# Differential attention: maps joined by the ratio of their sums, and modulation matmuls in four parts

## The chip, the cores and the metric

The kernel runs on one core of a Trainium2 chip. The metric is the device time of one execution in microseconds; lower is better. Before the change three runs took 1021.5, 1021.72 and 1024.05 us, a median of 1021.72.

## What is computed

One inference step of a backbone with two layers over 384 tokens (128 context, 256 latent) of 1024 channels. Layer 0 mixes tokens by grouped-query attention, layer 1 by differential attention; behind each stands a top-2 mixture of 16 experts. Each sub-layer is scaled, shifted and gated by a modulation vector, SiLU(cond) times a 1024 x 6144 matrix per layer. What the change touches is the second attention, cut to its core:

```python
def diff_attention(q, k, v, lam):          # 8 heads, 2 maps each
    sc = jnp.einsum('bqhmd,bkhmd->bhmqk', qb, k) * scale
    p = jax.nn.softmax(sc, axis=-1)
    a = p[:, :, 0] - lam * p[:, :, 1]
    return jnp.einsum('bhqk,bkhe->bqhe', a, v)

def b_finish(o, g_sub, lam_init, w_o):
    o = rms_norm(o, g_sub) * (1.0 - lam_init)   # over the 128 channels of a head
    return o.reshape(b, s, D_MODEL) @ w_o

m = jax.nn.silu(cvec) @ w_mod[l] + b_mod[l]      # modulation: shift, scale, gate, twice
```

Context tokens see 128 keys (a narrow step below), latent tokens 384 (a wide step). Everything is float32.

## The kernel before

Each engine runs its own instruction list, written out by hand; semaphores order them. Tokens lie in three tiles of 128 rows, t = 0 (context), 1 and 2 (latent). Both attentions are one loop of 24 steps plus 3, step i being (t, pair): in layer 0 two heads, in layer 1 the two maps of one head. Steps 0 to 7 are narrow, 8 to 23 wide.

In step i TensorE does four things in this order (`attention`, L734): `scores` of step i (two matmuls with 64 rows each, into banks 0 to 3 by turns, L698), `turn_p` of step i-2 (transposes of the map in 128-column blocks, L713), in some steps a whole modulation slot (`mod_slot`, L567 to L581), and `times_v` of step i-3 (L731, into bank 6). VectorE takes the row maximum of step i (L1188), finishes the map of step i-1 (`after_exp`), and copies the output of step i-3 from bank 6 (`take_o`). ScalarE copies the turned map of i-2 to SBUF (L1813) and takes the exponentials of step i, with their row sums by the accumulator (L1802).

In layer 1 `after_exp` turns two rows of exponentials into one map: the reciprocals of both sums (L1202), the second times -lambda (L1203), the first map scaled by its reciprocal (L1204), and the second scaled and added (L1205). `take_o` is a plain copy there (L1227). ScalarE then squares each head's 128 columns with an accumulated sum (`square_o`, L1820). At step 19 (`SUB_AT`) VectorE makes the variances of the first 16 heads, ScalarE their square roots (a load of its function table there and one back), and in steps 20 to 26 VectorE scales 16 heads one by one with the gain g_sub (L1244). The last 8 follow the loop, between the copies of the turned outputs (`oT_even` L1271 on VectorE, `oT_odd` L1851 on ScalarE) that feed the output projection (L644).

A modulation slot multiplies SiLU(cond), 32 columns wide, with a 1024 x 512 block of w_mod: 8 row blocks times 4 column groups, 64 matmul instructions of 128 columns (L579), into bank 7; ScalarE copies the result (`take_mod`, L1745) before the next slot may begin. Nine slots stand in the first attention, at steps 0, 3, ... 24, eight in the second, at steps 1, 4, ... 22 (`MOD_WITHIN`). Slot (1,j) is block j of layer 1. Their weights are loaded by SP's queue in the order of a list, each into a ring slot that an earlier use must have freed: the second output projection block waits for slot (1,8), and blocks (1,10) and (1,11) are queued behind it. POOL stores the finished modulation and loads its rows for the gates.

Of the kernel before, what the change touches and what calls it, by code (L numbers as in the profile page):

```python
# [9 lines left out]
ALU = mybir.AluOpType  # L10
# [59 lines left out]
def params(i):  # L70
# [8 lines left out]
    c[:, C_SUB:C_LAM] = i["g_sub_b"][0]  # L79
# [33 lines left out]
def hybrid_step_kernel(nc, t_):  # L113
# [10 lines left out]
    with ExitStack() as ctx:  # L124
# [71 lines left out]
        gsub = cf[:, C_SUB:C_LAM]  # L196
# [32 lines left out]
        sqo = work[:, W_SQ:W_SQ + 2 * P].rearrange("p (a b) -> p a b", a=2)  # L229
# [303 lines left out]
        SUB_AT = 19  # L533
        SUB_HEADS = {20: (0, 3), 21: (3, 6), 22: (6, 8), 23: (8, 10), 24: (10, 12), 25: (12, 14), 26: (14, 16)}
# [29 lines left out]
        def _(pe):  # L564
# [5 lines left out]
            def mod_slot(l, j):  # L570

                s = slot_ready("mod", l, j)
                if l == 0 and j == 0:
                    pe.wait_ge(S("cs_ready"), 1)
                if j or l:
                    pe.wait_ge(*at("mod_sb", l, mod_nth(l, j)))
                for k in range(KC):
# [169 lines left out]
            def o_transposes(l, t):  # L747
                for g in (2 * t, 2 * t + 1):
                    half = g % 2
                    pe.wait_ge(*(at("o_copied", 0, 8 * (t + 1)) if l == 0 else (S("o_ready"), t + 1)))  # L750
                    for c in range(4):
                        tr = pe.transpose(PS[:, g, P * c:P * (c + 1)], q[:, t, 4 * half + c::KC], ident)
# [10 lines left out]
            def turn_ffn(l):  # L763

                pe.wait_ge(*at("mod_sb", l, 12))
# [288 lines left out]
        def _(dve):  # L1054
# [136 lines left out]
            def after_exp(l, i):  # L1191
# [11 lines left out]
                dve.tensor_tensor(r[:, 1:2], r[:, 1:2], small[:, 4:5], ALU.mult)  # L1203
                link(dve.tensor_scalar(pr_[:, i % 2, 0, 0:nk], pr_[:, i % 2, 0, 0:nk], r[:, 0:1], None, ALU.mult))  # L1204
# [12 lines left out]
            def take_o(l, i):  # L1217
# [8 lines left out]
                else:  # L1226
                    dve.tensor_copy(q[:, t, P * pr:P * (pr + 1)], PS[:, 6, 0:P]).then_inc(S("o_copied"), 1)  # L1227

            def sub_var(o, n):

                dve.wait_ge(S("o_squared"), o + n)
# [8 lines left out]
            def sub_scale(lo, hi):  # L1240

                for n in range(lo, hi):
                    t, h = n // 8, n % 8
                    ins = dve.scalar_tensor_tensor(q[:, t, P * h:P * (h + 1)], q[:, t, P * h:P * (h + 1)],  # L1244
                                                   rs[:, n:n + 1], gsub, ALU.mult, ALU.mult)
                    if h == 7:
                        done(ins, "o_ready", t + 1)

            def attention(l):
                n = len(steps)  # L1250
                for i in range(n + 3):
# [12 lines left out]
                    if l == 1 and i in SUB_HEADS:  # L1264
                        sub_scale(*SUB_HEADS[i])

            def oT_even(l, ts):
                dve.wait_ge(*at("state_out", l, 32))
                for g in (2 * t for t in ts):
                    dve.wait_ge(*at("o_turned", l, g + 1))  # L1270
                    dve.tensor_copy(oT[:, 0:4, P * (g // 2):P * (g // 2 + 1)],  # L1271
                                    PS[:, g, :].rearrange("p (c n) -> p c n", c=4)).then_inc(S("oT_dve"), 1)
# [446 lines left out]
        def _(act):  # L1719
# [95 lines left out]
            def square_o(i):  # L1815
                t, pr = steps[i]
                act.wait_ge(*at("o_copied", 1, i + 1))
                if i >= 2:
                    act.wait_ge(S("o_squared"), i - 1)
# [209 lines left out]
```

## Time and profile before

| | us |
|---|---|
| median of three runs | 1021.72 |
| profiled execution, first to last instruction (span; the page gives no other time of it) | 1023.1 |
| first attention, first scores to last output product | 107.0 to 183.2 |
| second attention | 632.3 to 698.2 |
| TensorE busy | 955.7 |
| VectorE busy | 357.8 |
| ScalarE busy | 212.0 |

The page's times are of one execution under the profiler, 1.4 us above the median of the runs. TensorE's busy time counts pipelined matmuls whose ends are modelled. In the timelines, instructions of one line are merged into one row with a count; the time in brackets is how long the engine stood idle before the row, and what ended that. In the chain of waits each row is one piece of the path that ended last.

### The profile page before, as it was taken

To read this page: it belongs to the slowest core of one execution; us is meant where nothing else is said; L and a number is where in the kernel's file an instruction comes from. 1 tells how busy PE (TensorE), PEld (TensorE's weight loads), DVE (VectorE), ACT (ScalarE), POOL (GpSimd) and SP (SyncE) were. 2 spreads that over 40 slices of the span, in tenths; PEclk is the share of its full clock that TensorE was granted. 3 is DMA by queue.
4 is the path that set the end of the run, shared out by engine and by line. 5 is a ranking of instruction groups with operands and counts; after the bars stand their busy time and mean duration, and the time that the engine had idled before them with its cause. 6 is when DMAs were issued, how large, how long until landed. Compare 5 with 4: busy or idle time off the path is not lost.

```text
span 1023.1 us, 14468 instructions
## 1 busy us (share of the span) xinstructions
PE 955.7 (93%) x5544; PEld 462.7 (45%) x5544; DVE 357.8 (35%) x918; ACT 212.0 (21%) x556; POOL 52.9 (5%) x75
## 2 busy tenths in 40 slices
PE   3999999999899898999999999988999999989996
PEld 3444788556333232333444446665564333333332
DVE  2208554257233121212502113784564331121115
ACT  2212654012000000011410004682021000000103
POOL 0000010100100000002000000002000000000020
PEclk9999999999999999999999999999989999998999
DMA  9954769728999999999762335197269999999991
GB/s 375 423 229 165 316 261 421 287 103 321 418 420 420 421 420 421 421 421 392 289 250 82 122 125 173 54 421 281 103 270 385 420 419 421 421 418 423 421 406 77
DMA packets 49769, 323.17 MB, mean 316 GB/s; under 512 B 7287, under 2 KB 7799, under 8 KB 20236
## 3 DMA queue, kind: packets, MB, share of 16 engines
q1 hardware_dynamic: 34400, 281.31, 67.2%
q0 software_dynamic: 10160, 32.24, 8.1%
q10 hardware_dynamic: 5120, 8.39, 2.2%
q8 instruction: 60, 0.98, 0.4%
q14 instruction: 29, 0.24, 0.1%
HBM read 306.30 MB, written 18.51 MB: 317 GB/s over the span
## 4 chain that ended last, share of the span: by engine, by line
PE 70%; DMA 18%; DVE 5%; SPq 3%; issue 2%; ACT 1%; POOL 0%; DVEq 0%; POOLq 0%; ACTq 0%
PE PS L644 24%; PE PS L907 15%; DMA ring<-in_w_down_dram 11%; PE PS L957 6%; DMA work<-in_w_down_dram 6%; PE PS L579 4%; PE PS L731 3%; SPq L350 2%; PE PS L698 2%; PE PS L611 2%; PE PS L713 2%; PE PS L816 1%; DVE nm L1188 1%; DMA modsb<-h_scratch,idxi 1%; PE PS L796 1%
## 5 line engine op out<-in xcount | busy, mean ns | idle before, releaser
L644 PE MATMUL PS<-ring,work 128*128 128x512 f32 x576 | 251.6, 594 | 1.7 <-ACT work L1851 1.6
L644 PEld LDWEIGHTS PS<-ring,work 128*128 128x128 f32 x576 | 108.0, 190 | 132.1 <-issue 128.2
L907 PE MATMUL PS<-ring,gate_bc 128*64 128x512 f32 x704 | 156.6, 595 | 1.6 <-issue 1.6
L957 PE MATMUL PS<-ring,work 128*64 128x512 f32 x384 | 94.6, 637 | 13.7 <-DMA ring<-in_w_down_dram 12.6
L907 PEld LDWEIGHTS PS<-ring,gate_bc 128*64 128x64 f32 x704 | 49.5, 137 | 90.8 <-issue 90.5
L1532 DVE TENSOR_TENSOR gate_bc<-gate_bc,PS 128x256 f32<-128x256 f32 x36 | 15.2, 421 | 213.4 <-ACT gate_bc L1893 213.4
L907 PE MATMUL PS<-work,gate_bc 128*64 128x512 f32 x320 | 71.2, 595 | 0.0
L1893 ACT ACTIVATE gate_bc<-PS 128x256 f32<-128x256 f32 x36 | 13.8, 385 | 272.2 <-PE PS L907 272.2
L957 PEld LDWEIGHTS PS<-ring,work 128*64 128x64 f32 x384 | 28.0, 145 | 72.8 <-issue 51.4
L579 PE MATMUL PS<-ring,cs 128*32 128x128 f32 x1536 | 47.9, 278 | 2.6 <-ACT modsb L1745 2.6
L1899 ACT ACTIVATE work<-PS 128x512 f32<-128x512 f32 x32 | 19.1, 597 | 146.3 <-PE PS L957 146.3
L1802 ACT ACTIVATE work<-PS,nm 128x384 f32<-128x384 f32 (+1 forms) x96 | 48.2, 510 | 3.2 <-DVE nm L1188 2.9
L731 PE MATMUL PS<-work,gate_bc 128*128 128x64 f32 (+1 forms) x336 | 46.0, 277 | 1.0 <-DVE work L1224 0.5
L957 PE MATMUL PS<-work 128*64 128x512 f32 x192 | 44.0, 596 | 2.5 <-DMA work<-in_w_down_dram 2.5
L579 PEld LDWEIGHTS PS<-ring,cs 128*32 128x32 f32 x1536 | 41.4, 111 | 8.2 <-issue 7.5
L731 PEld LDWEIGHTS PS<-work,gate_bc 128*128 128x128 f32 x336 | 41.3, 191 | 4.5 <-issue 3.6
L1188 DVE TENSOR_REDUCE nm<-PS 128x2 f32<-128x768 f32 (+1 forms) x48 | 37.2, 777 | 16.3 <-PE PS L698 15.4
L907 PEld LDWEIGHTS PS<-work,gate_bc 128*64 128x64 f32 x320 | 23.2, 137 | 40.9 <-issue 40.9
L1537 DVE COPY work<-PS 128x256 f32<-128x256 f32 x36 | 15.3, 424 | 67.9 <-PE PS L941 67.8
L698 PE MATMUL PS<-work 64*128 64x384 f32 (+1 forms) x192 | 36.6, 462 | 2.3 <-DVE work L1176 1.4
L713 PE MATMUL PS<-cf,work 128*128 128x128 f32 x168 | 28.8, 288 | 8.0 <-DVE work L1205 8.0
L470 POOL DMA_INDIRECT modsb<-h_scratch,idxi x14 | 14.2, 1017 | 359.5 <-DVE idxi L1509 345.2
(263 smaller groups left out, 901.9 us busy)
## 6 DMA issues: line engine op xcount, KB each, us to landing
ring<-in_w_mod_dram SPq DMA_DIRECT2D x24, 2048.0 KB, 12.1
ring<-in_w_gate_dram SPq DMA_DIRECT2D x44, 1024.0 KB, 22.4
ring<-in_w_up_dram SPq DMA_DIRECT2D x44, 1024.0 KB, 24.7
ring<-in_w_down_dram SPq DMA_DIRECT2D x44, 1024.0 KB, 25.0
work<-in_w_gate_dram SPq DMA_DIRECT2D x20, 1024.0 KB, 19.6
work<-in_w_up_dram SPq DMA_DIRECT2D x20, 1024.0 KB, 21.9
work<-in_w_down_dram SPq DMA_DIRECT2D x20, 1024.0 KB, 27.5
ring<-in_w_qkv_b_dram SPq DMA_DIRECT2D x6, 2048.0 KB, 13.6
```

Of the source, the lines that this page charges most:

```text
L350: sp.dma_start(to, src.rearrange("a p n -> (a p) n")[:, 2048 * half:2048 * (half + 1)]).then_inc(sem, 16)
L579: mm = pe.matmul(PS[32 * g:32 * g + 32, 7, 0:P], cs[:, k, :], ring[:, s, 512 * k + P * g:512 * k + P * (g + 1)], start=(k == 0), stop=(k = ...
L611: mm = pe.matmul(PS[:, 2 * t, :], hT[:, k, P * t:P * (t + 1)], ring[:, s, 512 * k:512 * (k + 1)], start=(k == 0), stop=(k == KC - 1))
L644: mm = pe.matmul(PS[:, 2 * t, :], lhs[:, k, P * t:P * (t + 1)], ring[:, s, 512 * k:512 * (k + 1)], start=(k == 0), stop=(k == KC - 1))
L698: mm = pe.matmul(PS[:, 2 * (i % 2) + m, 0:nk], qT[64 * m:64 * m + 64, pr, P * t:P * (t + 1)], kT[64 * m:64 * m + 64, pr // 4 if l == 0 els ...
L713: tr = pe.transpose(PS[:, pT_bank(l, i, m), P * c:P * (c + 1)], pr_[:, i % 2, m, P * c:P * (c + 1)], ident)
L731: mm = pe.matmul(out, ptt[:, i % 2, m, P * c:P * (c + 1)], vals, start=(c == 0), stop=(c == len(bl) - 1))
L907: mm = pe.matmul(PS[64 * g:64 * g + 64, 4 * b + 1, :], xTx[:, k, :] if b else xTp[:, k, CAP * (e % 2):CAP * (e % 2 + 1)], w[:, 0:2, 512 * ...
L957: mm = pe.matmul(PS[64 * g:64 * g + 64, 4 * b + bank, :], hTt[:, b, f % 2, 64 * (f // 2):64 * (f // 2) + 64], w[:, 1024 * f + 512 * g:1024 ...
L1188: dve.tensor_reduce(nm[:, i % 2, :], PS[:, 2 * (i % 2):2 * (i % 2) + 2, 0:nk], X, ALU.max, negate=True).then_inc(S("nm_ready"), 1)
L1802: ins = act.activation(pr_[:, i % 2, m, 0:nk], PS[:, 2 * (i % 2) + m, 0:nk], ACT.Exp, bias=nm[:, i % 2, m:m + 1], accum_out=sm[:, i % 4, m ...
L1899: act.activation(ys[:, buf, :], PS[:, 4 * b + 3, :], ACT.Copy).then_inc(tile_sem(f"y_{tag(b)}", l), 1)
```

## The change

- Map: the first map is not scaled any more. The factor of the second becomes -lambda times the ratio of the sums, one instruction on one column, and the output is scaled by the first reciprocal as it is copied from bank 6.
- Squares: ScalarE squares four heads at a time into the free buffer of the gate rows, without the accumulator; VectorE sums each half row (`sub_sum`). Scaling is done four heads at a time (`sub_scale`), without the gain; the square roots move to step 20, the scalings to steps 21 to 24.
- Gain g_sub: a column of 128, applied in the copies of the turned outputs; for that the turning takes whole heads, and the output weights are laid out by head on the host.
- Modulation slots, in both attentions: four parts of 16 instructions each. Parts 0 and 1 stand in the slot's step before and behind `turn_p`, parts 2 and 3 in the next step likewise. ScalarE's copy moves one step later. `turn_ffn` of layer 0 waits for the last of layer 1's slots there.
- Behind the second loop: last sum and variance, then the copy of the first tile, the reciprocal, the second tile's copy, two scalings, the third.

```diff
-        SUB_AT = 19
-        SUB_HEADS = {20: (0, 3), 21: (3, 6), 22: (6, 8), 23: (8, 10), 24: (10, 12), 25: (12, 14), 26: (14, 16)}
+        SUB_AT = 20
+        SUB_HALVES = {21: 0, 22: 1, 23: 2, 24: 3}
...
+            def mod_slot(l, j, parts=range(4)):
+                s, _ = place[("mod", l, j)]
+                if 0 in parts:
+                    slot_ready("mod", l, j)
...
+                    if j or l:
+                        pe.wait_ge(*at("mod_sb", l, mod_nth(l, j)))
+                for k in (2 * part + i for part in parts for i in range(2)):
                     for g in range(4):
                         mm = pe.matmul(PS[32 * g:32 * g + 32, 7, 0:P], cs[:, k, :],
                                        ring[:, s, 512 * k + P * g:512 * k + P * (g + 1)], start=(k == 0), stop=(k == KC - 1))
-                mm.then_inc(S("mod_ps"), 1)
+                if 3 in parts:
+                    mm.then_inc(S("mod_ps"), 1)
...
             def attention(l):
                 n = len(steps)
+                def mod_part(i, side):
+                    for at_step, part in ((i, side), (i - 1, 2 + side)):
+                        if at_step in MOD_WITHIN[l]:
+                            mod_slot(*MOD_WITHIN[l][at_step], (part,))
                 for i in range(n + 3):
                     if i < n:
                         scores(l, i)
+                    mod_part(i, 0)
                     if 2 <= i < n + 2:
                         turn_p(l, i - 2)
-                    if i in MOD_WITHIN[l]:
-                        mod_slot(*MOD_WITHIN[l][i])
+                    mod_part(i, 1)
                     if i >= 3:
                         times_v(l, i - 3)
...
                 link(dve.reciprocal(r, sm[:, i % 4, :]))
-                dve.tensor_tensor(r[:, 1:2], r[:, 1:2], small[:, 4:5], ALU.mult)
-                link(dve.tensor_scalar(pr_[:, i % 2, 0, 0:nk], pr_[:, i % 2, 0, 0:nk], r[:, 0:1], None, ALU.mult))
+                link(dve.tensor_scalar(r[:, 1:2], r[:, 1:2], small[:, 4:5], sm[:, i % 4, 0:1], ALU.mult, ALU.mult))
                 dve.scalar_tensor_tensor(pr_[:, i % 2, 0, 0:nk], pr_[:, i % 2, 1, 0:nk], r[:, 1:2],
                                          pr_[:, i % 2, 0, 0:nk], ALU.mult, ALU.add).then_inc(S("a_ready"), 1)
...
-                    dve.tensor_copy(q[:, t, P * pr:P * (pr + 1)], PS[:, 6, 0:P]).then_inc(S("o_copied"), 1)
+                    dve.tensor_scalar(q[:, t, P * pr:P * (pr + 1)], PS[:, 6, 0:P], rsm[:, i % 4, 0:1], None,
+                                      ALU.mult).then_inc(S("o_copied"), 1)
+            def sub_sum(n):
+                dve.wait_ge(S("o_squared"), n + 1)
+                done(dve.tensor_reduce(ss[:, half_heads(n)[2]], squares(n).rearrange("p (h d) -> p h d", h=4), X, ALU.add),
+                     "o_summed", n + 1)
...
+            def sub_scale(n):
+                t, half, heads = half_heads(n)
+                o4 = q[:, t, half].rearrange("p (h d) -> p h d", h=4)
+                ins = dve.tensor_tensor(o4, o4, rs[:, heads].unsqueeze(2).to_broadcast([P, 4, P]), ALU.mult)
+                if n % 2:
+                    done(ins, "o_ready", t + 1)
...
                     if i >= 3:
                         take_o(l, i - 3)
+                    if l == 1 and i >= 8 and i % 4 == 0:
+                        sub_sum(i // 4 - 2)
                     if l == 1 and i == SUB_AT:
                         sub_var(0, 16)
                     if l == 1 and i == SUB_AT + 1:
                         sub_rstd(0, 16)
-                    if l == 1 and i in SUB_HEADS:
-                        sub_scale(*SUB_HEADS[i])
+                    if l == 1 and i in SUB_HALVES:
+                        sub_scale(SUB_HALVES[i])
...
-            oT_even(1, (0, 1))
+            sub_sum(5)
             sub_var(16, 8)
+            oT_even(1, (0,))
             sub_rstd(16, 8)
-            sub_scale(16, 24)
+            oT_even(1, (1,))
+            sub_scale(4)
+            sub_scale(5)
             oT_even(1, (2,))
...
+            def square_o(n):
+                t, half, heads = half_heads(n)
+                act.wait_ge(*at("o_copied", 1, heads.stop))
+                if n >= 4:
+                    act.wait_ge(S("o_summed"), n - 3)
+                act.activation(squares(n), q[:, t, half], ACT.Square).then_inc(S("o_squared"), 1)
...
-                    if i in MOD_WITHIN[l]:
-                        take_mod(*MOD_WITHIN[l][i])
+                    if i - 1 in MOD_WITHIN[l]:
+                        take_mod(*MOD_WITHIN[l][i - 1])
+                    if l == 1 and i >= 7 and i % 4 == 3:
+                        square_o(i // 4 - 1)
...
-                oT_odd(l, (0, 1))
+                oT_odd(l, (0,))
                 if l == 1:
                     root(8, 16)
-                oT_odd(l, (2,))
+                oT_odd(l, (1, 2))
```

## Rows read from the trace of the kernel before

**Rows 1.** page, part 1: busy us (share of span) xinstructions, by engine

```profile
PE 955.7 (93%) x5544; PEld 462.7 (45%) x5544; DVE 357.8 (35%) x918; ACT 212.0 (21%) x556; POOL 52.9 (5%) x75
```

**Rows 2.** by stretch: length, then busy PE, PEld, DVE, ACT, POOL; PEclk, DMA

```profile
142.41:172.15 29.74, 29.74 (x369) 23.75 (x369) 14.28 (x32) 13.73 (x44) 0.00 (x0) 1.00 1.01 410
...
646.23:680.45 34.22, 31.21 (x398) 21.08 (x397) 27.28 (x72) 24.91 (x91) 0.00 (x0) 1.00 0.51 205
```

**Rows 3.** chain of waits, first attention: start us, us, what

```profile
111.17 0.49 PE PS L698 x4
...
142.48 0.84 PE PS L698 x4
...
144.13 1.88 PE PS L579 x64
146.01 1.48 PE PS L731 x12
...
149.15 1.29 PE PS L731 x12
150.43 0.85 PE PS L698 x4
...
153.37 0.84 PE PS L698 x4
```

**Rows 4.** timeline at a slot, two windows: start us, us, what, [idle before]

```profile
144.06 0.27 PEld L579 LDWEIGHTS PS<-ring,cs 128*32 128x32 f32 x12 [0.17 <-issue]
144.06 0.43 PE L579 MATMUL PS<-ring,cs 128*32 128x128 f32 x8
...
144.06 1.96 PE L579 MATMUL PS<-ring,cs 128*32 128x128 f32 x64
```

**Rows 5.** timeline of PE, steps of both attentions

```profile
107.00 0.49 PE L698 MATMUL PS<-work 64*128 64x128 f32 x4 [0.72 <-DVE work L1176]
107.42 1.95 PE L579 MATMUL PS<-ring,cs 128*32 128x128 f32 x64
...
632.28 0.71 PE L698 MATMUL PS<-work 64*128 64x128 f32 x8 [0.72 <-DVE work L1176]
...
634.81 0.49 PE L698 MATMUL PS<-work 64*128 64x128 f32 x4
...
640.42 0.49 PE L698 MATMUL PS<-work 64*128 64x128 f32 x4
640.84 0.33 PE L713 MATMUL PS<-cf,work 128*128 128x128 f32 x1
...
641.35 0.49 PE L698 MATMUL PS<-work 64*128 64x128 f32 x4
...
662.91 0.92 PE L698 MATMUL PS<-work 64*128 64x384 f32 x4
...
664.91 0.92 PE L698 MATMUL PS<-work 64*128 64x384 f32 x4
...
690.29 0.92 PE L698 MATMUL PS<-work 64*128 64x384 f32 x4
```

**Rows 6.** timeline of DVE, single costs

```profile
96.56 0.95 DVE L1148 TENSOR_REDUCE ss<-work 128x12 f32<-128x768 f32 x1 [1.65 <-ACT work L1783]
...
656.25 0.41 DVE L1204 TENSOR_SCALAR work<-work,rsm 128x384 f32<-128x384 f32 x1
...
684.01 0.88 DVE L1244 SCALAR_TENSOR_TENSOR work<-work,rs,cf 128x128 f32<-128x128 f32 x3
...
699.19 1.49 DVE L1271 COPY work<-PS 128x512 f32<-128x512 f32 x2 [0.16 <-PE PS L752]
```

**Rows 7.** slot (1,10): SP issue; DMA, KB, us to landing; first use

```profile
662.55 0.91 SPq L342 DMA_DIRECT2D ring<-in_w_mod_dram  x2
...
ring<-in_w_mod_dram SPq DMA_DIRECT2D x1, 2048.0 KB, 13.2
...
677.70 1.95 PE L579 MATMUL PS<-ring,cs 128*32 128x128 f32 x64
```

More of the change, by code:

```diff
@@ L228, in hybrid_step_kernel @@
         lamv = gate_bc[:, 1, 0:256].rearrange("p (a b) -> p a b", a=4)
-        sqo = work[:, W_SQ:W_SQ + 2 * P].rearrange("p (a b) -> p a b", a=2)
         sqb = work[:, W_KT:W_KT + 4096]
@@ L530, in hybrid_step_kernel, with half_heads, squares @@
                       {i: (1, j) for i, j in zip(range(1, 24, 3), range(4, 12))})
-        SUB_AT = 19
-        SUB_HEADS = {20: (0, 3), 21: (3, 6), 22: (6, 8), 23: (8, 10), 24: (10, 12), 25: (12, 14), 26: (14, 16)}
+        SUB_AT = 20
+        SUB_HALVES = {21: 0, 22: 1, 23: 2, 24: 3}
+        def half_heads(n):
+            t, h = n // 2, n % 2
+            return t, slice(512 * h, 512 * (h + 1)), slice(4 * n, 4 * n + 4)
+        def squares(n):
+            return gate_ffn[:, n // 2 % 2, 512 * (n % 2):512 * (n % 2 + 1)]
         def pT_bank(l, i, m):
@@ L568, in slot_ready @@
                 return s
[L570 to L577, printed above, removed]
+            def mod_slot(l, j, parts=range(4)):
+                s, _ = place[("mod", l, j)]
+                if 0 in parts:
+                    slot_ready("mod", l, j)
+                    if l == 0 and j == 0:
+                        pe.wait_ge(S("cs_ready"), 1)
+                    if j or l:
+                        pe.wait_ge(*at("mod_sb", l, mod_nth(l, j)))
+                for k in (2 * part + i for part in parts for i in range(2)):
                     for g in range(4):
@@ L751, in o_transposes @@
                     for c in range(4):
-                        tr = pe.transpose(PS[:, g, P * c:P * (c + 1)], q[:, t, 4 * half + c::KC], ident)
+                        a = 4 * half + c
+                        tr = pe.transpose(PS[:, g, P * c:P * (c + 1)], q[:, t, P * a:P * (a + 1)] if l else q[:, t, a::KC], ident)
                     tr.then_inc(S("o_turned"), 1)
@@ L763, in turn_ffn @@
             def turn_ffn(l):
-                pe.wait_ge(*at("mod_sb", l, 12))
+                pe.wait_ge(*(at("mod_sb", 1, 12) if l else at("mod_sb", 1, 4)))
                 for i in range(4):
@@ L1238, in sub_rstd @@
                 link(dve.reciprocal(rs[:, o:o + n], rs[:, o:o + n]))
[L1240 to L1247, printed above, removed]
+            def sub_scale(n):
[4 more added lines that the diff above has]
+                    done(ins, "o_ready", t + 1)
             def attention(l):
@@ L1270, in oT_even @@
                     dve.wait_ge(*at("o_turned", l, g + 1))
-                    dve.tensor_copy(oT[:, 0:4, P * (g // 2):P * (g // 2 + 1)],
-                                    PS[:, g, :].rearrange("p (c n) -> p c n", c=4)).then_inc(S("oT_dve"), 1)
+                    dst, src = oT[:, 0:4, P * (g // 2):P * (g // 2 + 1)], PS[:, g, :].rearrange("p (c n) -> p c n", c=4)
+                    if l:
+                        dve.tensor_scalar(dst, src, gsub, None, ALU.mult).then_inc(S("oT_dve"), 1)
+                    else:
+                        dve.tensor_copy(dst, src).then_inc(S("oT_dve"), 1)
             def attn_to_ffn(l):
@@ L1830, in attention @@
                         exps(l, i)
-                    if i in MOD_WITHIN[l]:
-                        take_mod(*MOD_WITHIN[l][i])
+                    if i - 1 in MOD_WITHIN[l]:
+                        take_mod(*MOD_WITHIN[l][i - 1])
+                    if l == 1 and i >= 7 and i % 4 == 3:
+                        square_o(i // 4 - 1)
                     if l == 1 and i == SUB_AT:
-                        while squared < 16:
-                            square_o(squared)
-                            squared += 1
                         root(16)
-                    elif l == 1 and i >= 4 and squared < i - 3:
-                        square_o(squared)
-                        squared += 1
                 if l == 1:
-                    for i in range(squared, n):
-                        square_o(i)
+                    square_o(5)
             def oT_odd(l, ts):
@@ L1850, in oT_odd @@
                     act.wait_ge(*at("o_turned", l, g + 1))
-                    act.copy(oT[:, 4:8, P * (g // 2):P * (g // 2 + 1)],
-                             PS[:, g, :].rearrange("p (c n) -> p c n", c=4)).then_inc(S("oT_act"), 1)
+                    dst, src = oT[:, 4:8, P * (g // 2):P * (g // 2 + 1)], PS[:, g, :].rearrange("p (c n) -> p c n", c=4)
+                    if l:
+                        act.activation(dst, src, ACT.Copy, scale=gsub).then_inc(S("oT_act"), 1)
+                    else:
+                        act.copy(dst, src).then_inc(S("oT_act"), 1)
             def turned_x(l, t):
@@ L2009 @@
     given = {n: np.ascontiguousarray(inputs[n]) for n in _INS}
-    laid = {n: chunks(given[n]) for n in ("w_mod", "w_o_a", "w_o_b")}
-    laid |= {n: chunks_kp(given[n]) for n in ("w_qkv_a", "w_qkv_b")}
+    laid = {n: chunks(given[n]) for n in ("w_mod", "w_o_a")}
+    laid |= {n: chunks_kp(given[n]) for n in ("w_qkv_a", "w_qkv_b", "w_o_b")}
     for n in ("w_gate", "w_up", "w_down"):
```

13 lines of the change are left out of this document (2 added, 11 removed).

## The prediction

> **What bounds the kernel now.** I read first the profile page's busy shares, then the busy time of each engine in each stretch of the two attention stages, then the chain of waits and the timelines there. The page shows TensorE busy for 93% of the span [rows 1]. The change touches the two attention stages and the few microseconds behind the second, so it counts what bounds each of them. They differ, and that decides this case. In the middle of the first attention TensorE is busy for the whole stretch, 29.74 of 29.74 us [rows 2]: every nanosecond of TensorE work that is added there is paid in full. In the second attention it is busy 31.21 of 34.22 us between the scores of steps 8 and 20 [rows 2]; the 3.0 us that it waits are what a faster VectorE can give back at most in that stretch.
>
> **A modulation slot as it is.** In the first attention the scores of every third step lie 10.89 us apart (142.48 to 153.37), a step without a slot takes 2.94 (150.43 to 153.37) [rows 3]. So a slot costs 10.89 - 3 x 2.94 = 2.07 us of TensorE time. Its matmuls stream in groups of four: 8 of them take 0.43 us and 64 take 1.96 us [rows 4], so (1.96 - 0.43) / 14 = 0.109 us a group and 16 x 0.109 = 1.75 us a slot. The other 0.32 us are paid for going into the slot and out of it: 0.17 us in which the weight loads wait for nothing shown [rows 4], and 1.48 us instead of 1.29 for the product with V right behind it [rows 3]. The slot's weights have 32 columns, its neighbours' 128.
>
> **Slots in four parts.** A part is four groups, 0.44 us of streaming. Two of the four stand where the whole slot stood, between the turning of the map and the product with V; each pays the 0.32 again: 0.76 us. The other two stand between the scores and the turning. The scores have 64 rows to a matmul, a third shape, so their border exists already: narrow scores start 0.42 us before what follows both where that is a slot and where it is a turning (107.00 to 107.42, 640.42 to 640.84) [rows 5]. Only the border behind the part is new. I have no row of a slot followed by a turning; it lies between nothing and 0.32 us, and I take 0.14, a little under half, as the nearest row of a way out (1.48 against 1.29) is 0.19 with a wider product behind it. That part is then 0.58 us, and a slot 2 x (0.76 + 0.58) = 2.68 us, 0.61 more than before (0.33 with the border free, 0.97 with 0.32 at each).
>
> The Trainium skill (TensorEngine Tiling (Array Packing), Tiling Modes, Key Properties) says that a change of the tiling mode drains TensorE. By that rule a slot in four parts drains more often for the same products, and it speaks against this half of the change; the 0.32 us above agree with it, and the rule gives no time of its own.
>
> **First attention: +4.2 us.** Nine slots, at steps 0, 3, ... 24. Eight pay 0.61: +4.9. The one at step 0 has no turning or product between its parts, so they go in pairs; the scores of step 1 come half a slot (0.9 us) earlier, and the stall that ends with the scores at 111.17 [rows 3] shrinks until TensorE's own work fills it: -0.5. The last slot's parts reach into steps with no scores, where TensorE has some idle time: -0.2. No gain beyond these is possible in a stretch without a TensorE wait. Nothing else of the change runs here; the later copy of a slot (one step later on ScalarE) delays nothing, since the next slot is two steps off.
>
> **Second attention, VectorE.** Each head pair loses the scaling of the first map, 0.41 us wide [rows 6], of which about 0.34 is pitch; the scaled copy of the output costs as the plain one. Over 24 pairs that is about 16 x 0.34 + 8 x 0.21 = 7.1 us. It gains six sums over 128x512: a sum over 768 took 0.95 us [rows 6], so 0.65 each, five in the loop. Sixteen scalings (three take 0.88 [rows 6], so 0.29 each, 4.6 us) become four over 512 columns, 0.7 each by the copy of that size [rows 6]: -1.8. VectorE was busy 27.28 of the 34.22 us [rows 2]; it loses 12 x 0.41 and gains 3 x 0.65 there, about 24.3. ScalarE drops from 24.91 by the accumulator reads. Neither is near the bound, so TensorE sets the pace of the loop afterwards.
>
> **Second attention, TensorE.** A plain wide step is 2.00 us (662.91 to 664.91), a narrow one 0.93 (640.42 to 641.35) [rows 5]; half a slot, in each of two steps, is 1.34.
> - Steps 0 to 7, now 632.28 to 646.23, 13.95 us [rows 2, 5]. The scores of step 2 stand at 634.81, behind the slot [rows 5]; with half a slot in front they could come 0.9 earlier and then wait for the first exponentials: 0.65, an estimate. Then step 2 (no product with V yet, -0.42), 3 plain, 4 and 5 with halves, 6 plain, 7 with a half: 6 x 0.93 - 0.42 + 4 x 1.34 = 10.5, with the 1.9 before it 12.4: -1.55 (bounds -0.9 and -2.2).
> - Steps 8 to 19, now 34.22 us. Between two slots a full period is 8.77 us now (half of 662.91 to 680.45 [rows 2, 5]) and 3 x 2.00 + 2.68 = 8.68 then: nothing to speak of, because the switches eat what VectorE gives. In the first six steps (646.23 to 662.91, 16.68) the turnings and products of the narrow pairs are still in the pipe, 1.8 us shorter: 12.0 - 1.8 + 4 x 1.34 = 15.6, -1.1. Together -1.3.
> - A new wait, in step 19. The weights of slot (1,10) are queued on SP behind the second output projection block, which waits for slot (1,8): they are issued at 662.55 and land 13.2 us later [rows 7], 13.7 us after that slot's last matmul. Now they have 2 us to spare (its first matmul starts at 677.70 [rows 7]). Afterwards slot (1,8) ends in step 14 behind the turning, and (1,10) begins in step 19 before it: 0.77 + 4 x 2.00 + 2 x 1.34 + 0.85 = 12.3 us later. TensorE then waits 1.4 us for that DMA, and the turning, the products and the next scores queue behind it: +1.4. If the loop is slower than I think, this is less; if it is faster, it is more, so it caps the gain.
> - Steps 20 to the end. Scores 20 to 23 took 9.84 us (680.45 to 690.29 [rows 2, 5]), with the two table loads of the square root and the scalings in VectorE's way; 3 x 2.00 + 2 x 1.34 = 8.7 is TensorE's own need: -1.15. From there the shorter merge (-0.3) stands against a sum and a scaling (1.3 us) in step 24, ahead of the copy that the product with V waits for; the scalings before were there too: 0.
> - Behind the loop the first copy for the output projection stands behind the last sum and its variance: squares 0.6 and sum 0.65 after the last output copy. TensorE's turnings take until then but for about 0.4: +0.4. From there on TensorE bounds, as it does now.
>
> Together -1.55 - 1.3 + 1.4 - 1.15 + 0.4 = -2.2 us. Turning whole rows instead of strided columns changes no count; the new layout of the output weights moves the same bytes; the gain by column rides on copies that exist. The last slot's copy moves a step later on ScalarE, and with it POOL's store of the modulation and the row loads behind it; their first user is the gating behind the first half of the output projection, so they have that half as cover. What follows each attention hangs on its end (router, then expert order, then the expert loads at full DMA rate), so both shifts reach the end of the program.
>
> **Sum.** +4.2 - 2.2 = +2.0. The profiled execution's span is 1023.1 us, 1.4 above the median of the runs, 1021.72; a span of 1025.1, and 1023.7 for the median. Within 0.3% (3.1 us), about what a measurement of this kernel can tell from no change.
>
> **The rivals.**
> *Slower.* The place is the border between a part and the turning behind it, 16 of them in each attention. At 0.14 us it gives +2.0; each 0.01 more costs about 0.3 us over both stages, so from 0.18 on the result is over 0.3% slower, and at 0.23 it is +4.7, 1026.4. For it: the way out of a slot is 0.19 in [rows 3]. Against: part of that is the first weight load of a product with V.
> *Faster.* The switches are no price of the border but of the slot as a whole (its wait for the weights and for the previous copy), or overlap with what surrounds it. Then four parts cost the 2.07 of one: the first attention gains 0.7, the second runs at 8.07 a period and gains about 5, held back by the wait in step 19: 1016. For it: VectorE's saving is real, and the second loop has 3 us of waits. Against: all four slots in the middle of the first attention show the same 0.32, though weights and copy were long there.
> *The wait in step 19 is longer.* The loads share the queues with the state stores and the expert loads; 2 us more puts the time at 1025.7.
>
> **How the numbers follow.** The likeliest case, 0.6 in all: the borders cost 0.07 to 0.19 and the wait in step 19 is up to 2 us, 1021.5 to 1025.5. Slower rival 0.2, longer wait 0.07, faster rival and half-way cases to it 0.13. Over 0.3% slower (above 1024.8) is the slower rival, most of the longer wait and the top of the likeliest case: 0.33. Over 0.3% faster (below 1018.6): 0.13. Within: 0.54. The range takes both ends of the border's price but for their last tenths: 1019.3 to 1027.5.
>
> **What would show it.** In the first attention the span from the scores of step 0 to the last product grows by about 4 us, with TensorE still without waits and the product pieces behind a part at about 1.48. In the second the period is near 8.7, VectorE waits for TensorE, and one matmul of the slot line waits about 1.4 us for the modulation weights. I am wrong if the first attention keeps its length, or if a turning right behind a part starts as soon as one behind scores.

## The result and the profile after

Against the kernel before on the same chip, 20 runs each, the changed kernel takes **1.0028** of its time, 95% interval [1.0017, 1.0038]: 1027.07 us median beside 1024.25. On the 1021.72 of the prediction's time that is 1024.6, where 1023.7 was forecast. It is slower: the interval lies clear of 1, though the 0.28% stay inside the 0.3% that the prediction set as the bound.

Page of the kernel after, part 1 (answers to [rows 1]): TensorE is 4.0 us busier, VectorE no less busy at all, ScalarE 6.3 us less.

```profile
PE 959.7 (94%) x5544; PEld 457.9 (45%) x5544; DVE 358.4 (35%) x882; ACT 205.7 (20%) x514; POOL 52.9 (5%) x75
```

By stretch of the kernel after (columns as in [rows 2]): eight steps of the first attention, with three slots in them, and the second from the scores of step 8 to those of 20. TensorE waits 1.8 us in the latter, where it waited 3.0; the stretch is still 0.6 us longer, because TensorE has 1.8 us more to do.

```profile
142.69:174.18 31.49, 31.49 (x369) 23.21 (x369) 14.84 (x32) 13.74 (x45) 1.71 (x2) 1.00 1.01 408
648.24:683.06 34.82, 33.04 (x397) 20.43 (x396) 27.95 (x63) 21.53 (x68) 0.00 (x0) 1.00 0.45 178
```

Chain of waits of the kernel after, first attention (answers to [rows 3]; L709 scores, L589 slot, L724 turning, L742 product):

```profile
142.69 0.85 PE PS L709 x4
143.53 0.57 PE PS L589 x16
144.11 0.81 PE PS L724 x6
144.91 0.57 PE PS L589 x16
145.49 1.48 PE PS L742 x12
...
151.25 0.85 PE PS L709 x4
152.10 0.80 PE PS L724 x6
152.90 1.29 PE PS L742 x12
154.19 0.84 PE PS L709 x4
```

A part is 0.57 us on either side of the turning, 0.13 more than the 0.44 that its groups stream; the turning is 0.81 with or without a part before it; the product is 1.48 behind a part and 1.29 elsewhere. So a slot costs 4 x 0.57 + 2 x 0.19 = 2.66, and the period is 154.19 - 142.69 = 11.50 us where it was 10.89.

TensorE's timeline of the kernel after, in the second attention: the first part of slot (1,10), the last two turnings, the last product and the output projection (in brackets the idle time before a row and what ended it).

```profile
680.57 0.65 PE L589 MATMUL PS<-ring,cs 128*32 128x128 f32 x16 [1.46 <-DMA ring<-in_w_mod_dram]
...
695.54 0.55 PE L724 MATMUL PS<-cf,work 128*128 128x128 f32 x3 [0.41 <-DVE work L1222]
...
697.44 0.55 PE L724 MATMUL PS<-cf,work 128*128 128x128 f32 x3 [0.64 <-DVE work L1222]
...
699.50 0.91 PE L742 MATMUL PS<-work,gate_bc 128*128 128x128 f32 x6 [0.80 <-DVE work L1244]
...
703.10 1.13 PE L655 MATMUL PS<-ring,work 128*128 128x512 f32 x2 [0.51 <-DVE work L1297]
```

The new wait for slot weights is there, 1.46 us, and the wait for the first copy behind the loop, 0.51.

### The profile page after: what moved, and what is told of

Its sections match the earlier page's. It is cut to its first block, busy times and chain, and to the rows that moved or that the text cites. A ratio compares the mean times of both kernels' runs of the same rounds, so it can differ in the third digit from the quotient of the medians.

```text
span 1024.8 us, 14375 instructions
## 1 busy us (share of the span) xinstructions
PE 959.7 (94%) x5544; PEld 457.9 (45%) x5544; DVE 358.4 (35%) x882; ACT 205.7 (20%) x514; POOL 52.9 (5%) x75
## 4 chain that ended last, share of the span: by engine, by line
PE 67%; DMA 21%; DVE 4%; SPq 3%; issue 3%; ACT 1%; DVEq 0%; POOL 0%; POOLq 0%
PE PS L655 24%; PE PS L925 14%; DMA ring<-in_w_down_dram 11%; PE PS L975 6%; DMA work<-in_w_down_dram 5%; PE PS L589 4%; PE PS L742 3%; SPq L349 3%; PE PS L709 2%; PE PS L724 2%; DMA modsb<-h_scratch,idxi 2%; PE PS L622 2%; DMA ring<-in_w_mod_dram 1%; PE PS L834 1%; PE PS L950 1%
## 5 line engine op out<-in xcount | busy, mean ns | idle before, releaser
L975 PE MATMUL PS<-ring,work 128*64 128x512 f32 x384 | 91.6, 619 | 16.2 <-DMA ring<-in_w_down_dram 15.1
L589 PE MATMUL PS<-ring,cs 128*32 128x128 f32 x1536 | 57.2, 277 | 4.1 <-ACT modsb L1775 2.6
L589 PEld LDWEIGHTS PS<-ring,cs 128*32 128x32 f32 x1536 | 37.8, 109 | 24.9 <-issue 20.6
L742 PE MATMUL PS<-work,gate_bc 128*128 128x64 f32 (+1 forms) x336 | 47.4, 281 | 1.3 <-DVE work L1244 0.8
L742 PEld LDWEIGHTS PS<-work,gate_bc 128*128 128x128 f32 x336 | 41.3, 191 | 7.5 <-issue 4.7
L709 PE MATMUL PS<-work 64*128 64x384 f32 (+1 forms) x192 | 37.3, 463 | 1.9 <-DVE work L1194 1.4
L1843 ACT COPY gate_bc<-PS 128x384 f32<-128x384 f32 (+1 forms) x48 | 19.6, 407 | 59.8 <-PE PS L724 59.6
```

The lines of the kernel that those rows point to most:

```text
L709: mm = pe.matmul(PS[:, 2 * (i % 2) + m, 0:nk], qT[64 * m:64 * m + 64, pr, P * t:P * (t + 1)], kT[64 * m:64 * m + 64, pr // 4 if l == 0 els ...
L742: mm = pe.matmul(out, ptt[:, i % 2, m, P * c:P * (c + 1)], vals, start=(c == 0), stop=(c == len(bl) - 1))
L975: mm = pe.matmul(PS[64 * g:64 * g + 64, 4 * b + bank, :], hTt[:, b, f % 2, 64 * (f // 2):64 * (f // 2) + 64], w[:, 1024 * f + 512 * g:1024 ...
L1843: act.copy(ptt[:, i % 2, m, 0:nk], PS[:, pT_bank(l, i, m), 0:nk]).then_inc(S("pT_act"), 1)
```

## Experiments

The experiments were timed in 6 to 12 runs each, beside 17 to 35 of the kernel before. The table gives, from each profile, the first attention and the second (first scores to last product) and the gap from there to the output projection, then the sum of the three against that of before, and beside it the measured ratio less one, times 1024 us. "Whole" is a slot in one piece.

| kernel | first | second | gap | sum, us | measured, us [95%] |
|---|---|---|---|---|---|
| before | 76.2 | 65.9 | 2.1 | | |
| after | 81.2 | 64.7 | 2.7 | +4.4 | +2.9 [1.7, 3.9] |
| first_whole | 76.2 | 64.5 | 2.7 | -0.8 | -2.6 [-4.3, -0.8] |
| parts_only | 81.2 | 64.9 | 2.1 | +4.0 | +1.7 [0.2, 3.3] |
| weights_first | 81.2 | 63.2 | 2.7 | +2.9 | +1.7 [-0.1, 3.6] |
| both_whole | 76.3 | 65.9 | 3.5 | +1.4 | -1.0 [-3.1, 0.9] |
| both_whole_again | 76.8 | 66.2 | 2.7 | +1.5 | -1.0 [-2.4, 0.2] |
| merge_only | 76.7 | 63.6 | 2.1 | -1.7 | -3.8 [-5.2, -2.3] |
| front_whole | 74.8 | 61.0 | 2.7 | -5.8 | -6.6 [-8.4, -4.6] |
| front_halves | 74.8 | 59.9 | 2.7 | -6.9 | -6.6 [-8.9, -4.2] |
| front_parts_tail | 75.3 | 63.0 | 2.8 | -3.2 | -3.2 [-4.5, -1.7] |
| merge_front_halves | 74.8 | 59.2 | 2.1 | -8.2 | -7.3 [-9.4, -5.1] |
| halves_behind | 78.9 | 64.5 | 2.7 | +1.9 | +2.2 [0.4, 3.8] |

Each stage time is of one execution. With the same slots in the first attention it comes out at 76.2 to 76.3 us in three kernels, and at 76.7 and 76.8 in merge_only and both_whole_again; front_parts_tail's 75.3 stands beside 74.8 likewise. In these three TensorE pauses 0.73 to 1.01 us among the scores of step 2, for nothing that the profile shows.

**The two halves of the change, each without the other.** first_whole is the changed kernel with the first attention's slots as before:

```diff
+        SLOT_PARTS = ({0: [], 1: [(0, (0, 1, 2, 3))]},
+                      {0: [(0, (0,)), (1, (2,))], 1: [(0, (1,)), (1, (3,))]})
+        COPY_LATER = (0, 1)
...
-                    for at_step, part in ((i, side), (i - 1, 2 + side)):
-                        if at_step in MOD_WITHIN[l]:
-                            mod_slot(*MOD_WITHIN[l][at_step], (part,))
+                    for later, parts in SLOT_PARTS[l][side]:
+                        if i - later in MOD_WITHIN[l]:
+                            mod_slot(*MOD_WITHIN[l][i - later], parts)
...
-                    if i - 1 in MOD_WITHIN[l]:
-                        take_mod(*MOD_WITHIN[l][i - 1])
+                    if i - COPY_LATER[l] in MOD_WITHIN[l]:
+                        take_mod(*MOD_WITHIN[l][i - COPY_LATER[l]])
```

`SLOT_PARTS` says for each layer and side of the turning (0 ahead, 1 behind) which parts of a slot stand there, and how many steps after the slot's own. All later schemes are this list.

> The changed kernel, but with the modulation slots of the first attention whole again, where they stood before. Theory (each border between a 32-column part and a 128-column neighbour is paid, and the first attention has no waits to pay it from): its period goes back from 11.50 to 10.89 us, the first attention from 81.2 to about 76.2 us, the whole to 2 us under the kernel before, ratio 0.998. Rival (the loss sits in the second attention and behind it): ratio stays near 1.003.

Measured 0.9975 [0.9958, 0.9992], first attention 76.18: the parts there are the whole of that stage's loss, and the rest of the change is a gain. parts_only is the kernel before with the slots in parts alone (cut to the loop):

```diff
+                    mod_part(i, 0)
                     if 2 <= i < n + 2:
                         turn_p(l, i - 2)
-                    if i in MOD_WITHIN[l]:
-                        mod_slot(*MOD_WITHIN[l][i])
+                    mod_part(i, 1)
```

> The kernel before with nothing but the slots in four parts, in both attentions. Theory (once the slots are in parts TensorE's own work sets the pace of the second loop, so the shorter merge adds next to nothing): first attention +5 us, second -1 to -2 us, ratio 1.003 to 1.004, within 1 us of the changed kernel; second period 8.7 us. Rival (the merge is what makes the second attention shorter): second attention no shorter than 65.9 us, ratio 1.005 or more.

Measured 1.0017 [1.0002, 1.0032]. Its second attention, 64.87 us, is that of the full change (64.69): once TensorE's slots are in parts, joining the maps and squaring by four add 0.2 us, or 0.3 without the wait for the weights in step 19, which is 1.32 us here and 1.46 in the full change.

**The wait in step 19.** weights_first changes the order of SP's list alone (each block keeps its ring slot):

```diff
-                  [("wo", 1, j) for j in range(2)] + [("mod", 1, j) for j in (10, 11)])
+                  [("wo", 1, 0)] + [("mod", 1, j) for j in (10, 11)] + [("wo", 1, 1)])
```

> The changed kernel with one order changed: the loads of modulation blocks (1,10) and (1,11) stand ahead of the second output projection block on SP's queue. Theory: TensorE's wait of 1.46 us for the modulation weights in step 19 goes and nothing takes its place, ratio 1.0014 from 1.0028. Rival (the wait only stood in front of others, on VectorE's table-load steps): the wait goes, but scores 20 to 23 stretch by as much, ratio 1.0028.

In its TensorE timeline the part of slot (1,10) follows the scores of its step with no wait:

```profile
678.11 0.92 PE L709 MATMUL PS<-work 64*128 64x384 f32 x4
678.95 0.64 PE L589 MATMUL PS<-ring,cs 128*32 128x128 f32 x16
```

The second attention is 1.52 us shorter than in the changed kernel, the whole of the wait. The ratio, 1.0017 [0.9999, 1.0035], can't tell that from the change's 1.0028; the stage does.

**What the joined maps save.** merge_only is the kernel before with the three lines of `after_exp` and `take_o`:

```diff
-                dve.tensor_tensor(r[:, 1:2], r[:, 1:2], small[:, 4:5], ALU.mult)
-                link(dve.tensor_scalar(pr_[:, i % 2, 0, 0:nk], pr_[:, i % 2, 0, 0:nk], r[:, 0:1], None, ALU.mult))
+                link(dve.tensor_scalar(r[:, 1:2], r[:, 1:2], small[:, 4:5], sm[:, i % 4, 0:1], ALU.mult, ALU.mult))
...
-                    dve.tensor_copy(q[:, t, P * pr:P * (pr + 1)], PS[:, 6, 0:P]).then_inc(S("o_copied"), 1)
+                    dve.tensor_scalar(q[:, t, P * pr:P * (pr + 1)], PS[:, 6, 0:P], rsm[:, i % 4, 0:1], None,
+                                      ALU.mult).then_inc(S("o_copied"), 1)
```

> The kernel before with the merge alone: factor of the second map as lambda times the ratio of the sums, the first map not scaled, output scaled as copied; squares, scalings, gain and whole slots as before. Theory (VectorE saves 0.17 us in a wide step: 0.37 us of the scaling go, 0.10 come with the two-operation factor, 0.06 or more with the scaled copy and its border): the period of three wide steps falls from 8.77 to about 8.4 us, the second attention from 65.9 to about 63.7, ratio 0.998. Rival (the saving of the prediction, 0.34 us in a wide and 0.21 in a narrow step): period about 7.9, second attention about 60.5, ratio 0.995. Rival (nothing, the slot step covers it): 65.9, ratio 1.000.

VectorE's timeline of merge_only, the same copy one period of three wide steps apart: 671.74 - 663.34 = 8.40 us, where it was 8.77.

```profile
663.34 0.35 DVE L1226 TENSOR_SCALAR work<-PS,rsm 128x128 f32<-128x128 f32 x1 [1.23 <-PE PS L731]
...
671.74 0.35 DVE L1226 TENSOR_SCALAR work<-PS,rsm 128x128 f32<-128x128 f32 x1 [1.23 <-PE PS L731]
```

Period and second attention (63.64) are the first theory's, and the saving is half of what the prediction gave the merge. The ratio, 0.9963 [0.9949, 0.9978], is better than that theory's 0.998: on its own the merge is a gain.

**Whole slots in both, twice.** both_whole and both_whole_again are the same kernel, the changed one with slots as before in both attentions.

```diff
+        SLOT_PARTS = ({0: [], 1: [(0, (0, 1, 2, 3))]},
+                      {0: [], 1: [(0, (0, 1, 2, 3))]})
```

> The changed kernel with whole slots in both attentions, so only merge, squares, scaling and gain are new. Theory: first attention as before; the second is set by TensorE's 3 x 2.00 + 2.07 = 8.07 us a period against 8.77, so it comes to about 62 us from 65.9, with 0.5 us given back behind the loop: ratio 0.9965. Rival (the merge is hidden behind other waits, and the parts are needed to bring it out): second attention 65 us or more, ratio 0.999 to 1.000.

> The kernel of both_whole once more, to see whether the fall of the granted clock at the end of its second attention comes with the kernel or with that execution. Theory (the fall came with that execution): from the last scores to the last product 7.9 to 8.6 us with products of 0.9 us, second attention 64 to 64.6 us, ratio 0.997 to 0.999. Rival (the waits of TensorE in the last steps bring it on each time): products of 1.5 us again, second attention 65.8, ratio 0.999.

The first was a miss: 0.9990 [0.9970, 1.0009], second attention 65.85 where 62 was expected. Its period is 8.40 us (copies at 653.63 and 662.03), not 8.07, since the merge saves half: some 1.8 us over the sixteen wide steps. Another part of the miss is in TensorE's clock. By stretch of both_whole (the value behind the counts is the granted clock): 0.57 behind 693, that is mostly the 1.2 GHz level.

```profile
684.00:693.00 9.00, 6.55 (x95) 5.12 (x95) 8.34 (x21) 6.79 (x18) 1.87 (x2) 1.00 1.01 420
693.00:701.00 8.00, 7.31 (x36) 7.01 (x37) 3.80 (x9) 2.15 (x4) 1.20 (x3) 0.57 0.67 260
```

In the second execution the end ran at full clock, and the fall stands elsewhere. By stretch of both_whole_again:

```profile
650.00:654.00 4.00, 2.74 (x22) 1.52 (x26) 3.89 (x9) 2.28 (x9) 0.00 (x0) 0.90 0.00 0
654.00:658.00 4.00, 4.00 (x66) 3.06 (x58) 1.27 (x4) 1.50 (x6) 0.00 (x0) 0.68 0.01 4
```

Its TensorE timeline there, a wait for the map and the slot behind it, 3.44 us for the 1.95 that a slot takes in [rows 4, 5]:

```profile
652.89 0.67 PE L727 MATMUL PS<-cf,work 128*128 128x128 f32 x3 [1.22 <-DVE work L1225]
653.49 3.44 PE L592 MATMUL PS<-ring,cs 128*32 128x128 f32 x64
```

So it is no property of the last steps. Both times TensorE had just waited, 27 and 32% of the stretch before; but merge_only waited as much at its end (2.52 us busy of 4.00 from 692 to 696) at full clock, and no other trace has a fall inside the second attention. What decides is not settled. From the last scores to the last product the second execution took 7.99 us, within that theory's 7.9 to 8.6. Without the fall this kernel's second attention would be about 66.20 - 1.6 = 64.6 us (steps 8 to 14 took 18.41 us here, 16.81 in the first execution). The ratio is again 0.9990 [0.9977, 1.0002].

**Price by place.** front_whole puts each slot in one piece between the scores and the turning, in both attentions, with the loads in the order of weights_first; front_halves does so in the first attention, and in the second puts two halves there, in steps i and i+1. The list of front_halves (front_whole has its first entry for both layers):

```diff
+        SLOT_PARTS = ({0: [(0, (0, 1, 2, 3))], 1: []},
+                      {0: [(0, (0, 1)), (1, (2, 3))], 1: []})
```

> The changed kernel, but each modulation slot is one piece of 16 groups between the scores and the turning, in both attentions, and SP loads slots (1,10) and (1,11) ahead of the second output projection block. Theory (a piece pays one border price wherever it adjoins matmuls of another shape, and ahead of the turning it is the smaller one, 0.57 against 0.76 us a part of 0.44 us streaming): a slot is 1.75 + 0.13 = 1.88 us against 2.07 before; first attention 76.2 - 8 x 0.19 = 74.7 us; second about 63.6 (64.5 without the fall of the clock in both_whole, less 5 x 0.19). Total about 1019.5, ratio 0.995. Rival (the border price belongs to the slot, not to the place: 2.07 stays): first attention 76.2, second 64.5, ratio 0.998.

> As front_whole in the first attention; in the second each slot is two pieces of 8 groups, both between scores and turning, in step i and i+1. Theory (TensorE sets the pace of the second attention as soon as slots are cut): a slot is 2 x (0.87 + 0.13) = 2.0 us against 2.68 in four parts, the period of three wide steps falls from 8.66 to about 8.0 us, the second attention from 63.2 (with the loads in this order) to about 60 us; ratio 0.9925 with the first attention at 74.7. Rival (VectorE or the chain between maximum, exponential and turning sets the pace of wide steps, so that cutting the parts' price gains nothing): second attention stays near 63, ratio 0.995.

Chain of front_whole, first attention (L712 scores, L592 slot, L727 turning, L745 product): the slot takes 1.88 us as ever, and no product pays 1.48 any more. Period 149.68 - 138.98 = 10.70.

```profile
138.98 0.85 PE PS L712 x4
139.83 1.88 PE PS L592 x64
141.71 0.81 PE PS L727 x6
142.52 1.29 PE PS L745 x12
...
149.68 0.84 PE PS L712 x4
```

First attention 74.77, expected 74.7. Ratio 0.9936 [0.9918, 0.9955]. The second attention came out at 60.99, 2.6 us better than expected, and TensorE's timelines show why. In both_whole a turning waited for VectorE's map and the slot stood behind it; in front_whole the slot fills that wait.

both_whole:

```profile
684.82 0.55 PE L727 MATMUL PS<-cf,work 128*128 128x128 f32 x3 [0.85 <-DVE work L1225]
685.29 1.95 PE L592 MATMUL PS<-ring,cs 128*32 128x128 f32 x64
```

front_whole, right behind the scores:

```profile
662.06 1.96 PE L592 MATMUL PS<-ring,cs 128*32 128x128 f32 x64
663.94 0.55 PE L727 MATMUL PS<-cf,work 128*128 128x128 f32 x3
```

front_halves: 0.9936 [0.9913, 0.9959], second attention 59.88, expected 60. The ratio can't tell it from front_whole; the stage is 1.1 us shorter. Its chain has a period of 667.96 - 659.96 = 8.00 us, TensorE's own need (3 x 2.00 + 2 x 1.01); the rival, that VectorE holds the wide steps at their length, falls.

```profile
659.96 0.84 PE PS L712 x4
660.80 1.01 PE PS L592 x32
...
667.96 0.85 PE PS L712 x4
```

halves_behind is the other end: the changed kernel with the first attention's slots in two halves behind the turning.

```diff
+        SLOT_PARTS = ({0: [], 1: [(0, (0, 1)), (1, (2, 3))]},
+                      {0: [(0, (0,)), (1, (2,))], 1: [(0, (1,)), (1, (3,))]})
```

> The changed kernel with the first attention's slots in two halves, both behind the turning, in steps i and i+1; the second attention as changed (four parts). Theory (the price of a piece is that of its place: 0.32 us behind the turning, 0.13 ahead of it): a slot is 1.75 + 2 x 0.32 = 2.39 us, the first attention 76.2 + 8 x 0.32 = 78.7 us, ratio 1.0005. Rival (every border costs the mean of the four parts, (2.68 - 1.75) / 4 = 0.23 us): 2.21 us a slot, 77.3 us, ratio 0.999. Rival (four pieces cost what they cost because there are two in each step): 81 us, ratio 1.003.

Its chain: 1.01 us a half, as in front, and the product behind it 1.48.

```profile
145.43 1.01 PE PS L592 x32
146.44 1.48 PE PS L745 x12
```

First attention 78.86 (theory 78.7, mean border 77.3): the price goes by the place. Ratio 1.0021 [1.0004, 1.0037], above the 1.0005 expected, as the sum of its stages, +1.9 us, has it.

**The end of the second attention.** front_parts_tail has the first attention of front_whole, four parts in the second, the order of loads of weights_first, and one scaling later:

```diff
-        SUB_HALVES = {21: 0, 22: 1, 23: 2, 24: 3}
+        SUB_HALVES = {21: 0, 22: 1, 23: 2, 25: 3}
```

> As front_whole in the first attention, slots in four parts in the second, same order of loads, and the fourth scaling (sub_scale(3)) one step later, at step 25 in place of 24. Theory (at the end of the second loop a sum and a scaling of 0.67 and 0.69 us stand together on VectorE ahead of a copy out of bank 6, and 0.80 us of TensorE's wait for that copy is theirs; one in each step lies beside the products): second attention 63.17 - 0.7 = 62.5 us, first 74.7; total about 1018.5, ratio 0.994. Rival (the scaling delays the next copy as much): 63.2 stays.

Ratio 0.9969 [0.9956, 0.9983], second attention 62.98 against 63.17 in weights_first: 0.2 of the 0.7 expected. TensorE's last product in front_parts_tail:

```profile
693.46 0.91 PE L745 MATMUL PS<-work,gate_bc 128*128 128x128 f32 x6 [0.61 <-DVE work L1247]
```

The wait is 0.61 where it was 0.80. That copy itself waits for the product before it (0.57 us idle on VectorE ahead of it), so the rest of the wait is not the scaling's. merge_front_halves is merge_only with the slots and the loads of front_halves, so squares, scalings and gain are those of the kernel before:

```diff
+        SLOT_PARTS = ({0: [(0, (0, 1, 2, 3))], 1: []},
+                      {0: [(0, (0, 1)), (1, (2, 3))], 1: []})
```

> As front_halves, but squares, sums, scaling and gain as in the kernel before (ScalarE squares and sums head by head, VectorE scales head by head with the gain, plain copies of the turned outputs); the merge by the ratio stays. Theory (the four-heads form costs time at the end: from the last scores to the last product 8.7 to 8.9 us with it, 7.6 in merge_only without it, and 2.69 against 2.14 us up to the output projection): the second attention falls from 59.9 to about 58.6 us and the gap behind it to 2.14, ratio 0.992. Rival (the head-by-head scalings delay the last steps as much once TensorE's slots are shorter): 59.9 and 2.14, ratio 0.993. Rival (the four-heads form saves what it costs): ratio 0.9936 or more.

Second attention 59.16, gap 2.14, ratio 0.9929 [0.9908, 0.9950]. The stages say 1.3 us better than front_halves, between theory and first rival; the intervals of the ratios overlap. It beats both kernels: 0.9929 / 1.0028 = 0.990 of the changed one.

## Why the prediction was nearly right, term by term

| term, us | predicted | in the traces |
|---|---|---|
| eight slots of the first attention | 8 x 0.61 = +4.9 | seven at 0.61, the last 0.84: +5.1 |
| slot of step 0; idle time at the last slot | -0.5; -0.2 | 0; in the row above |
| second attention, steps 0 to 7 | -1.55 | -1.4 |
| steps 8 to 19, wait included | -1.3 + 1.4 | +0.6, wait 1.46 |
| steps 20 to 23 | -1.15 | -1.2 |
| from the last scores to the last product | 0 | +0.8 |
| behind the loop | +0.4 | +0.55 |
| sum | +2.0 | +4.4 |

**Right:** the main step. The price of a part in each place, 0.58 and 0.76 predicted, 0.57 and 0.57 + 0.19 read, gives the 0.61 a slot; first_whole and halves_behind move it as it says. One remark of mine was wrong beside it: a turning behind a part *is* as fast as one behind scores (0.81 and 0.80), which I had named as a sign against me. The 0.13 lies within the part, whichever side of the turning it stands on, so the sum held. The Trainium skill (TensorEngine Tiling (Array Packing), Tiling Modes, Key Properties) says that changing the tiling mode drains TensorE; the 0.13 us a piece and 0.19 on the product behind one fit that, but no row shows a drain itself, and the turning behind a piece pays nothing.

The new wait in step 19, the steps 20 to 23 and the gap behind the loop came at nearly their price, and weights_first shows the wait's cause.

**Mis-sized: VectorE's saving.** I wrote that each wide pair loses 0.34 us and that "the scaled copy of the output costs as the plain one". VectorE's timeline of the kernel before, one wide pair, from the reciprocals to the next maximum, 664.75 to 666.21, 1.46 us:

```profile
664.75 0.15 DVE L1202 RECIPROCAL rsm<-sm 128x2 f32<-128x2 f32 x1
664.94 0.16 DVE L1203 TENSOR_TENSOR rsm<-rsm,small 128x1 f32<-128x1 f32 x1
665.02 0.41 DVE L1204 TENSOR_SCALAR work<-work,rsm 128x384 f32<-128x384 f32 x1
665.47 0.62 DVE L1205 SCALAR_TENSOR_TENSOR work<-work,rsm 128x384 f32<-128x384 f32 x1
666.00 0.28 DVE L1227 COPY work<-PS 128x128 f32<-128x128 f32 x1
666.21 0.94 DVE L1188 TENSOR_REDUCE nm<-PS 128x2 f32<-128x768 f32 x1
```

and of the kernel after, 660.71 to 662.00, 1.29 us:

```profile
660.71 0.15 DVE L1220 RECIPROCAL rsm<-sm 128x2 f32<-128x2 f32 x1
660.89 0.27 DVE L1221 TENSOR_SCALAR rsm<-rsm,small,sm 128x1 f32<-128x1 f32 x1
661.20 0.62 DVE L1222 SCALAR_TENSOR_TENSOR work<-work,rsm 128x384 f32<-128x384 f32 x1
661.74 0.35 DVE L1244 TENSOR_SCALAR work<-PS,rsm 128x128 f32<-128x128 f32 x1
662.00 0.68 DVE L1250 TENSOR_REDUCE ss<-gate_ffn 128x4 f32<-128x512 f32 x1
```

(The last row is a sum that the change put there; the next maximum follows it.) The scaling's 0.41 goes, but the factor now holds the next instruction back 0.31 us (0.08 of pitch before), and the scaled copy takes 0.26 of pitch for 0.21: a pair saves 0.17. Over steps 8 to 19 that is 12 x 0.17 = 2.0 us, and three sums of 0.68 take as much: VectorE is busy 27.95 us there, 27.28 before, where I had reckoned 24.3. A wait of 0.32 us for VectorE's map is left in step 10, and steps 8 to 13 gave 0.7 us instead of 1.1. Elsewhere in the loop this hardly showed, since TensorE set the pace; merge_only shows it undisguised.

**Failed: two covers that weren't there, and half a slot not counted.** At step 0 the scores of step 3 stand 4.15 us behind those of step 0, 4.17 before ([rows 5] to the 111.17 of [rows 3]): nothing of the stall came back. The extra piece took 0.13 of it, and the scores of step 2 now hold TensorE for 0.92 us up to the turning behind them (107.66 to 108.58); no row says for what. The last slot's parts found no idle time. And from the last scores to the last product I put nothing, although the second half of the last slot now stands there, in step 23. By stretch (length, then busy times as in [rows 2]) of the kernel before, the kernel after and parts_only:

```profile
690.29:698.18 7.89, 5.40 (x40) 4.32 (x40) 6.41 (x21) 4.27 (x17) 1.87 (x2) 1.00 1.02 412
691.73:700.41 8.68, 6.83 (x72) 5.16 (x72) 7.34 (x17) 4.35 (x13) 1.87 (x2) 1.00 1.01 420
693.18:701.91 8.73, 6.75 (x72) 5.10 (x72) 7.40 (x24) 5.57 (x22) 1.87 (x2) 1.00 1.01 419
```

TensorE has 32 more instructions there, half a slot, and 1.43 us more work; shorter waits take back 0.64 of it. parts_only, with the scalings of before, pays as much. What I did cost at nothing, a sum and a scaling of 0.67 and 0.69 us on VectorE ahead of the copy that the last product waits for, is the smaller part: that wait is 0.80 where it was 0.47, and front_parts_tail took 0.2 out of it.

**Luck in the number, and what stays open.** The stages sum to +4.4 us, more than twice the +2.0, and near the slower rival's +4.7 though the border cost less than it says. The runs say only +2.9 [1.7, 3.9], and parts_only, first_whole and merge_only too come out some 2 us below their stages. A part of this is likely TensorE's clock outside the stages; no run tests it by itself. In the thirteen traces the first scores stand at 103.9 to 107.3 us: in seven the granted clock falls between 22 and 30 us, and they stand at 105.95 or later; in six it doesn't, and they stand at 104.8 or earlier. Four microseconds of the kernel before, then of the kernel after (the clock is the third number from the end):

```profile
26.00:30.00 4.00, 4.00 (x7) 1.58 (x6) 1.90 (x6) 0.00 (x0) 0.00 (x0) 0.62 1.01 430
26.00:30.00 4.00, 4.00 (x11) 1.80 (x10) 1.09 (x4) 0.00 (x0) 0.00 (x0) 1.00 1.03 438
```

The same sixteen projection matmuls take 8.80 us in the first and 7.11 in the second. From 22 to 26 us TensorE had been busy 1.45 us in the kernel before and 1.75 in the kernel after, but also 1.75 in first_whole, where the clock fell. The runs differ the same way: the mean granted clock of first_whole, parts_only and merge_only is 0.988, 0.987 and 0.987, beside 0.985 in the runs of the kernel before timed with each; in merge_front_halves, which came out 0.9 us above its stages, it is 0.984 beside 0.986. A thousandth of the clock is at most 1 us of 1024, an estimate. Whether the change moves the falls, or they come as they come, no run here tells; the stretch between the attentions (448.4 to 451.7 us) and what follows the second gap (320.5 to 323.4) stay open altogether.

## What to carry to other kernels

A piece of matmuls of another shape had an entry price here and could slow what stood behind it: where TensorE has no waits, keep it whole and put it where its follower doesn't pay. Where TensorE does wait, put it ahead of the instruction that waits, not behind it; cutting is worth its borders only if it fills a wait. When work moves to a later step, look for the piece that now stands behind the last one that you counted. Price a rewritten short chain from one reciprocal to the next maximum, not by the instruction that it drops.

## What was not expected of the hardware

- A slot's piece cost 0.13 us over its streaming in every place and size that was run (0.57 for 16, 1.01 for 32, 1.88 for 64 instructions); the product with V behind one takes 0.19 more, a turning nothing.
- A two-operation tensor_scalar with two column operands takes 0.27 us on a 128x1 column, 0.16 for the tensor_tensor that it replaced.
- The granted clock fell to the 1.2 GHz level ahead of the first attention in seven of thirteen traces, and inside the second attention in both executions of one kernel, at different places, both behind waits of TensorE; one slot then took 3.44 us for 1.95.
